# FFN loop of a hybrid retention/state-space block: five mixed pairs in place of four, and the down columns added to the residual by adding transfers

## The chip, the cores and the metric

One NeuronCore of one Trainium2 chip runs the whole program. The metric is the device time of one execution in microseconds. The kernel before takes 1094.08 us, the median of three runs (1093.38 to 1094.35).

## The reference

One encoder block on `x` (1 x 256 x 2048, float32): an RMSNorm, an input projection, eight retention heads, a diagonal state-space group, an output projection, and then the part that the change is in, a dense SwiGLU feed-forward layer with `D_FF` = 5632, a residual add and a last RMSNorm:

```python
h = rmsnorm(x, norm_ffn_g[l])
x = x + (jax.nn.silu(h @ w_gate[l]) * (h @ w_up[l])) @ w_down[l]
return rmsnorm(x, norm_final_g)
```

`h` is 256 x 2048, `w_gate` and `w_up` are 2048 x 5632, `w_down` is 5632 x 2048.

## The kernel before

**Split products.** Every float32 product is made of three fp32r matmuls. ScalarE copies a tile to an fp32r tile (`w_hi`, `mix_hi`), VectorE subtracts that from the source to get the rest (`w_lo`, `mix_lo`), and TensorE multiplies hi by hi, hi by lo and lo by hi. Each weight chunk is 512 KB, two blocks of 128 x 512, loaded by SyncE into a ring of six (`raw`, `raw_more`), and `w_hi`/`w_lo` hold four chunks (`SPL`).

**The FFN loop.** `D_FF` is cut into 11 groups of 512 columns (`FG`). The first group's gate and up products come ahead of the loop. The loop makes ten turns (`turn(j)`, `FG - 1`; the tenth is written out after the loop). A turn has 24 chunks (`TURN`). Chunks 0 to 15 are eight units of two chunks, one of `w_gate` and one of `w_up`, for group j + 1. Chunks 16 to 23 are the down product of group j: four output columns of 512, two chunks each. The products of the 11th group follow after the tenth turn as a tail.

**Units.** A unit multiplies 2 x 2 blocks of `h` (two token halves, two blocks of 128 channels) with 2 x 2 blocks of weights, and the eight block products can be had with seven. In a plain unit (`C`, `plain_unit`) TensorE makes eight products, 24 matmuls of 128 x 512. In a mixed unit (`S`, `mixed_unit`) it makes seven, 21 matmuls: nine on `w_hi`/`w_lo`, then twelve on four sums of weight blocks, `mix_hi`/`mix_lo`, ahead of which it waits for `mix_low`. `UNITS = "CSCSSCSC"` says which unit is which: units 1, 3, 4 and 6 are mixed. The results of a turn gather in seven banks of PSUM; VectorE sums them in `first_sums` and `last_sums`, and the silu, the product, a transpose (`turn_blocks`) and 16 small transfers of the GpSimd queue (`move`) bring the group's activations to `ffT_hi`/`ffT_lo` for the next turn's down product.

**What each queue does for a unit, in order.**
- ScalarE (`pair_high`): the high part of chunk c (`loop_high`, 1024 columns), of chunk c + 1 (1024 columns, in a mixed unit 512), and in a mixed unit `mix_high`, two copies of 1024 columns. `loop_high(c)` waits until TensorE is done with chunk c - 4; the first copy of `mix_high` waits until the mixed unit two before has been multiplied (`mix_free`).
- VectorE: in a mixed unit `mix_sums` (one op of 1024 columns, two dependent ones of 512), then `pair_low`: the low part of chunk c, of chunk c + 1 (in a mixed unit 512 columns), and `mix_low` of 2048 columns. `mix_sums` is one unit ahead only at the end of a turn, where it stands between the down adds.
- TensorE starts a unit when both low parts are there (`low_done`).

**Down columns.** Column `col` of the down product lands in banks 6 and 7 or 4 and 5. VectorE adds it to the residual `x2` in SBUF (`down_col`, L1381, 1024 columns) and counts `cols_added`; TensorE waits for that before it uses the banks again. At the end of a turn VectorE's order is: low parts of chunks 24 and 25 (unit 0 of the next turn), the add of column 2, `mix_sums` of unit 1, the add of column 3, `pair_low` of unit 1. ScalarE's is: high parts of 24, 25, 26, half of 27, `mix_high` of unit 1. GpSimd does nothing in the loop but `move`.

Of the kernel before, what the change touches and what calls it, by code (L numbers as in the profile page):

```python
# [28 lines left out]
P = 128  # L29
# [36 lines left out]
UNITS = "CSCSSCSC"  # L66
# [84 lines left out]
def build(nc, A, out):  # L151
# [20 lines left out]
    with ctx:  # L172
# [8 lines left out]
            [("ffT_hi", [P, 4, SEQ], F32R), ("ffT_lo", [P, 4, SEQ], F32R), ("ff_act", [P, TOK, NCOL], F32), ("h_sum", [P, 4, SEQ], F32)],  # L181
        )
        actB_hi, actB_lo, ffT_hi, ffT_lo, ff_act, h_sum = (
# [41 lines left out]
             ("sC_hi", [P, 4, 2, P], F32R), ("sC_lo", [P, 4, 2, P], F32R)],  # L225
        )
        s_plain = [[m["sC_hi"][:, i] for i in range(4)], [m["sC_lo"][:, i] for i in range(4)]]
# [12 lines left out]
            [("mix_hi", [P, 2, 4, NCOL], F32R), ("mix", [P, 4, NCOL], F32), ("s_sum", [P, 6, P], F32)],  # L240
            [("x_gain", [P, TOK, D_MODEL], F32)],
        )
        mix_hi, mix, s_sum = (m[k] for k in ("mix_hi", "mix", "s_sum"))
# [9 lines left out]
        for part, x in enumerate((m["sB_hi"], m["sB_lo"])):  # L253
            s_mixed[part] += [x[:, i] for i in range(2)]
        wbT, dec, sT = (m[k] for k in ("wbT", "dec", "sT"))
# [49 lines left out]
            "zT_ready sqT_ready ssm_hi ssm_lo sq_added ssq_mm ssq_ready cols_added last_added h2_mm h2_hi h2_lo x2_sq silu_ready ff_ready "  # L305
# [5 lines left out]
        d_cols_pool = [sem(f"d_cols_pool{i}") for i in range(COLS_MOVED)]  # L311
        d_last, d_last_pool = sem("d_last"), sem("d_last_pool")
# [52 lines left out]
        def column_combos(c):  # L365
            one = 2 * c if 2 * c in MIXED else 2 * c + 1
            return MIXED.index(one), PLAIN.index(4 * c + 1 - one), one - 2 * c
# [166 lines left out]
        def _(act):  # L534
# [35 lines left out]
            def combo_high(c):  # L570

                act.wait_ge(S["s_summed"], c + 1)
                i, k, _ = column_combos(c)
                nc.scalar.activation(s_mixed[0][i], s_sum[:, 0:4], ACT.Copy).then_inc(S["s_hi"], 1)
                nc.scalar.activation(s_plain[0][k], s_sum[:, 4:6], ACT.Copy).then_inc(S["s_hi"], 1)
# [253 lines left out]
            def x2_square(c):  # L829

                act.wait_ge(S["cols_added"], 5 + c)
# [72 lines left out]
            with act.Fori(0, FG - 2) as j:  # L904
                turn(j)
# [21 lines left out]
        def _(dve):  # L927
# [309 lines left out]
            def out_col_ret(c):  # L1237

                if c == 0:
                    dve.wait_ge(d_xres, 16)  # L1240
                dve.wait_ge(S["pe_done"], RET0 + 4 * (c + 1))
                cols = x2[:, :, NCOL * c:NCOL * (c + 1)]
                b0 = 2 * (c % 2)
                tt(cols, ps[:, b0:b0 + 2], cols, ALU.add).then_inc(S["cols_added"], 1)

            def out_col_ssm(c):
# [4 lines left out]
                dve.wait_ge(S["cols_added"], c + 1)  # L1251
# [3 lines left out]
                last.then_inc(S["cols_added"], 1)  # L1255
# [21 lines left out]
            def combos(c):  # L1277

                _, _, one = column_combos(c)
                pair = h_sum[:].rearrange("p (u k) (t s) -> p u k t s", u=2, t=TOK)  # L1280
                (a11, a21), (a12, a22) = ([pair[:, one, k, t] for t in range(TOK)] for k in range(2))
                plain = pair[:, 1 - one]
                dve.wait_ge(S["h_summed"], 3 * c + 1)
                if c:
                    dve.wait_ge(S["s_lo"], 2 * c)
                tt(s_sum[:, 0], a21, a22, ALU.add).then_inc(S["h_summed"], 1)
                tt(s_sum[:, 2], a21, a11, ALU.subtract)
                tt(s_sum[:, 4:6], plain[:, :, 0], plain[:, :, 1], ALU.subtract)
                dve.wait_ge(S["h_summed"], 3 * c + 2)
                tt(s_sum[:, 1], s_sum[:, 0], a11, ALU.subtract).then_inc(S["h_summed"], 1)  # L1290
                dve.wait_ge(S["h_summed"], 3 * c + 3)
                tt(s_sum[:, 3], a12, s_sum[:, 1], ALU.subtract).then_inc(S["s_summed"], 1)

            def combo_low(c):

                i, k, _ = column_combos(c)
                dve.wait_ge(S["s_hi"], 2 * c + 2)
                tt(s_mixed[1][i], s_sum[:, 0:4], s_mixed[0][i].bitcast(F32), ALU.subtract).then_inc(S["s_lo"], 1)
                tt(s_plain[1][k], s_sum[:, 4:6], s_plain[0][k].bitcast(F32), ALU.subtract).then_inc(S["s_lo"], 1)
# [19 lines left out]
            def mix_low(c, turn=None):  # L1319
# [3 lines left out]
                tt(mix_lo[:, q % 2], mix[:], mix_hi[:, q % 2].bitcast(F32), ALU.subtract).then_inc(S["mix_low"], 1)  # L1323
# [27 lines left out]
            def turn_column(c):  # L1351

                dve.wait_ge(S["cols_added"], 5 + c)
# [19 lines left out]

            def down_col(chunks, before, c):


                dve.wait_ge(S["pe_done"], chunks)
                dve.wait_ge(S["cols_added"], before)
                b0 = 6 - 2 * (c % 2)
                cols = x2[:, :, NCOL * c:NCOL * (c + 1)]  # L1380
                tt(cols, ps[:, b0:b0 + 2], cols, ALU.add).then_inc(S["cols_added"], 1)  # L1381
# [100 lines left out]
            def down_add(j, col):  # L1482
                down_col(j * TURN + (LOOP0 + 2 * GRP + 2 * col + 2), j * 4 + (col + 5), col)

            def turn(j, last=False):
# [12 lines left out]
                ff(j + 2)  # L1498
                if last:
                    loop_low(d + 4, j)  # L1500
                    turn_blocks(FG, (FG - 1) * MOVED)
                    down_add(j, 0)
                else:
                    down_add(j, 0)
                    loop_low(d + 4, j)
# [4 lines left out]
                down_add(j, 1)  # L1510
                if last:
                    loop_low(TURN, j)
                    loop_low(TURN + 1, j)
                    down_add(j, 2)
# [5 lines left out]
                    down_add(j, 3)  # L1520
                else:
                    pair_low(TURN, j)
                    down_add(j, 2)
                    mix_sums(TURN + 2, j)
                    down_add(j, 3)
# [6 lines left out]
            def add_col(col):  # L1532
# [3 lines left out]
                dve.wait_ge(S["cols_added"], 4 * (FG - 1) + col + 5)  # L1536
# [11 lines left out]
            def add_part(i):  # L1548
# [3 lines left out]
                if i == 4:  # L1552
                    dve.wait_ge(S["cols_added"], 4 * FG + 4)
# [44 lines left out]
        def _(pool):  # L1598
# [111 lines left out]
            pool.wait_ge(S["turned"], COLS_MOVED + FG)  # L1710
            pool.wait_ge(S["ffT_lo_ready"], FG - 1)
            move(pool, PAIRS[8:], ff_turned, ff_moved, d_last_pool)
# [22 lines left out]
        def _(pe):  # L1735
# [275 lines left out]
            def h2_transposes(c):  # L2011
                pe.wait_ge(S["cols_added"], 5 + c)
# [87 lines left out]
            for n in range(RET0, FFN0):  # L2100
                idx, i = divmod(n - RET0, 4)
                c, part = idx % 4, idx // 4
                if i == 0 and idx >= 2:
                    pe.wait_ge(S["cols_added"], idx - 1)
# [22 lines left out]
            def turn(j):  # L2127
                shared, own = {B_P2, B_P3, B_P4, B_P5}, {B_P1, B_P6, B_P7}
                for u in range(GRP):
# [13 lines left out]
                for c in range(2 * GRP, TURN):  # L2143
# [5 lines left out]
                    if k == 0 and col >= 2:  # L2149
                        pe.wait_ge(S["cols_added"], j * 4 + (7 + col))  # L2150
# [111 lines left out]
```

## Time and profile before

| what | value |
|---|---|
| median of three runs | 1094.08 us |
| the profiled execution's own time | 1094.19 us |
| its span | 1092.1 us |
| TensorE busy | 1080.7 us, 99% of the span |
| VectorE busy | 936.1 us, 86% |
| ScalarE busy | 601.1 us, 55% |
| GpSimd busy | 189.9 us, 17% |
| granted TensorE clock, mean | 0.998 of full speed |
| loop turns, length of one | ten, 62.8 us |

The profiled execution's time is 2.1 us above its span, since the span reaches from the first to the last instruction. Busy shares are means over stages; within the loop all turns look alike, so one turn can be read for all.

### The profile page before, as it was taken

The page shows a single profiled execution, that of the slowest core. Times are in us where ns is not written, and L with a number is a line of the kernel's source. Part 1 is how long each engine was busy: PE and PEld are TensorE (multiplying, and loading weights), DVE is VectorE, ACT ScalarE, POOL GpSimd, SP SyncE. Part 2 cuts the span into 40 slices and gives each one's busy share as a digit, 9 for nine tenths or more (in the row PEclk, how much of TensorE's full clock was granted, in tenths as well). Part 3 has the DMA queues.
Part 4 walks back from the last instruction along what each step waited for, and adds up shares of the span by engine and source line. Part 5 has one row for each costly group of instructions (what it writes and reads, how often), then busy time and mean ns, then how long its engine had stood idle before and what let it go on. Part 6 is the DMA issues. An engine that isn't in the chain of part 4 may idle for free.

```text
span 1092.1 us, 15574 instructions
## 1 busy us (share of the span) xinstructions
PE 1080.7 (99%) x5386; PEld 892.1 (82%) x5386; DVE 936.1 (86%) x1043; ACT 601.1 (55%) x738; POOL 189.9 (17%) x322
## 2 busy tenths in 40 slices
PE   9999999999999999999999999999999999999997
PEld 7878778888988888888888888888888888888886
DVE  7999998754875788989898998989899898989987
ACT  7569544445753565545555464655546465555544
POOL 7130143320100320311030302003030300303011
PEclk9999999999999999999999999999999999999999
DMA  9884588864665677666576666658566665757662
GB/s 360 286 232 147 179 235 242 268 191 150 212 218 187 205 221 229 214 206 212 197 230 220 185 228 204 201 191 241 200 210 214 207 206 182 229 192 231 214 213 113
DMA packets 123802, 232.18 MB, mean 213 GB/s; under 512 B 12016, under 2 KB 19568, under 8 KB 123120
## 3 DMA queue, kind: packets, MB, share of 16 engines
q1 hardware_dynamic: 113392, 215.10, 61.1%
q0 software_dynamic: 9952, 15.62, 5.4%
q10 hardware_dynamic: 416, 0.92, 0.2%
q8 instruction: 25, 0.41, 0.2%
q14 instruction: 17, 0.14, 0.0%
HBM read 218.09 MB, written 5.11 MB: 204 GB/s over the span
## 4 chain that ended last, share of the span: by engine, by line
PE 80%; DVE 13%; DMA 3%; issue 2%; ACT 1%; DVEq 0%; POOL 0%; SPq 0%; POOLq 0%; ACTq 0%
PE ps L1787 36%; PE ps L1751 31%; DVE w_lo L941 4%; PE ps L1778 3%; PE ps L1771 3%; PE ps L1775 3%; DMA raw<-in_w_in 2%; DVE w_lo L947 1%; DVE wb L1074 1%; DVE wb L1072 1%; ACT w_hi L544 1%; DVE wb_t L1073 1%; PE ps L2095 1%; PE ps L2096 1%; PE ps L2097 1%
## 5 line engine op out<-in xcount | busy, mean ns | idle before, releaser
L550 ACT ACTIVATE w_hi<-raw 128x1024 fp32r<-128x1024 f32 (+1 forms) x166 | 156.7, 955 | 191.2 <-PE ps L1787 117.7
L544 ACT ACTIVATE w_hi<-raw 128x1024 fp32r<-128x1024 f32 x135 | 142.7, 1060 | 154.0 <-DMA raw<-in_w_in 53.2
L941 DVE TENSOR_TENSOR w_lo<-raw,w_hi 128x1024 fp32r<-128x1024 f32 x136 | 163.8, 1220 | 63.7 <-ACT w_hi L544 63.1
L424 POOL DMA_DIRECT2D ff_moved<-ff_turned x184 | 97.0, 536 | 601.7 <-DVE ff_turned L1365 543.3
L947 DVE TENSOR_TENSOR w_lo<-raw,w_hi 128x1024 fp32r<-128x1024 f32 (+1 forms) x166 | 176.3, 1088 | 23.7 <-ACT w_hi L550 22.9
L550 ACT ACTIVATE w_hi<-raw_more 128x1024 fp32r<-128x1024 f32 x82 | 84.5, 1054 | 54.9 <-PE ps L1751 36.5
L947 DVE TENSOR_TENSOR w_lo<-raw_more,w_hi 128x1024 fp32r<-128x1024 f32 x82 | 97.4, 1218 | 8.4 <-ACT w_hi L550 8.4
L559 ACT ACTIVATE mix_hi<-mix 128x1024 fp32r<-128x1024 f32 x80 | 83.5, 1056 | 21.9 <-DVE mix L1312 15.2
L1323 DVE TENSOR_TENSOR mix_lo<-mix,mix_hi 128x2048 fp32r<-128x2048 f32 x40 | 91.4, 2285 | 0.0
L1751 PE MATMUL ps<-w_hi,ffT_hi 128*128 128x512 f32 x320 | 85.6, 389 | 0.0
L1751 PE MATMUL ps<-w_lo,ffT_hi 128*128 128x512 f32 x320 | 85.6, 389 | 0.0
L1751 PE MATMUL ps<-w_hi,ffT_lo 128*128 128x512 f32 x320 | 85.5, 389 | 0.0
L1751 PEld LDWEIGHTS ps<-w_hi,ffT_hi 128*128 128x128 f32 x320 | 60.1, 188 | 12.5
L1751 PEld LDWEIGHTS ps<-w_lo,ffT_hi 128*128 128x128 f32 x320 | 60.1, 188 | 12.5
L1751 PEld LDWEIGHTS ps<-w_hi,ffT_lo 128*128 128x128 f32 x320 | 60.1, 188 | 12.5
L1787 PE MATMUL ps<-w_hi,h2B_hi 128*128 128x512 f32 x160 | 52.8, 391 | 0.1
L1787 PE MATMUL ps<-w_lo,h2B_hi 128*128 128x512 f32 x160 | 52.9, 392 | 0.0
L1787 PE MATMUL ps<-w_hi,h2B_lo 128*128 128x512 f32 x160 | 52.9, 391 | 0.0
L1787 PE MATMUL ps<-w_lo,actA_hi 128*128 128x512 f32 x160 | 52.5, 389 | 0.0
L1787 PE MATMUL ps<-w_hi,actA_hi 128*128 128x512 f32 x160 | 52.5, 389 | 0.0
L1787 PE MATMUL ps<-w_hi,actA_lo 128*128 128x512 f32 x160 | 52.5, 389 | 0.0
L1312 DVE TENSOR_TENSOR mix<-raw 128x1024 f32<-128x1024 f32 x40 | 48.8, 1220 | 1.4 <-DMA raw<-in_w_up 0.9
(362 smaller groups left out, 2238.4 us busy)
## 6 DMA issues: line engine op xcount, KB each, us to landing
raw<-in_w_in SPq DMA_DIRECT2D x79, 512.0 KB, 5.4
raw<-in_w_gate SPq DMA_DIRECT2D x68, 512.0 KB, 3.9
raw<-in_w_up SPq DMA_DIRECT2D x68, 512.0 KB, 4.6
raw<-in_w_down SPq DMA_DIRECT2D x46, 512.0 KB, 4.1
raw_more<-in_w_down SPq DMA_DIRECT2D x42, 512.0 KB, 4.5
raw<-in_w_out SPq DMA_DIRECT2D x32, 512.0 KB, 4.1
raw_more<-in_w_gate SPq DMA_DIRECT2D x20, 512.0 KB, 4.5
raw_more<-in_w_up SPq DMA_DIRECT2D x20, 512.0 KB, 5.5
```

Source lines behind the costliest of these rows:

```text
L424: eng.dma_start(moved[32 * b:32 * b + 32, :, a].rearrange("p t k j -> p t (k j)"), turned[32 * a:32 * a + 32, b].rearrange("p t k j -> p t ...
L544: nc.scalar.activation(w_hi[:, n % SPL], raw[:, n % RAW], ACT.Copy).then_inc(S["high_done"], 1)
L550: nc.scalar.activation(w_hi[:, c % SPL, at], raw_of(c)[:, at], ACT.Copy).then_inc(S["high_done"], 1)
L559: nc.scalar.activation(mix_hi[:, q % 2, half_], mix[:, half_], ACT.Copy).then_inc(S["mix_high"], 1)
L941: tt(w_lo[:, n % SPL], raw[:, n % RAW], w_hi[:, n % SPL].bitcast(F32), ALU.subtract).then_inc(S["low_done"], 1)
L947: tt(w_lo[:, c % SPL, at], raw_of(c)[:, at], w_hi[:, c % SPL, at].bitcast(F32), ALU.subtract).then_inc(S["low_done"], 1)
L1312: tt(mix[:, 0:2], b12.unsqueeze(1).to_broadcast([P, 2, NCOL]), blocks[:, 0::3], ALU.subtract).then_inc(S["mix_step"], 1)
L1323: tt(mix_lo[:, q % 2], mix[:], mix_hi[:, q % 2].bitcast(F32), ALU.subtract).then_inc(S["mix_low"], 1)
L1751: ins = mm(ps[:, banks + t], blocks[k][kind == 1][:, tok], w[:, s, at], start=first and kind == 0 and k == 0, stop=last and kind == 2 and ...
L1771: mm(ps[:, banks + t], blocks[k][0][:, tok], w_hi[:, s, at], start=first and k == 0, stop=False)
L1775: mm(ps[:, banks + t], blocks[k][1][:, tok], w_hi[:, s, at], start=False, stop=False)
L1787: ends[bank] = mm(ps[:, bank], x[kind == 1], w[b], start=kind == 0 and bank in fresh, stop=kind == 2 and bank in done)
```

## The change

A fifth unit is mixed: `UNITS` becomes `"CSSSCSSC"`, so units 1, 2, 3, 5 and 6 are mixed. The down columns leave PSUM by another way: ScalarE copies each to one of two SBUF tiles (`column_out` to `col_a`/`col_b`), and the GpSimd queue adds it to `x2` with a transfer that accumulates (`accum_op=ALU.add`), one of 512 KB for each column. VectorE's `down_col` is gone. TensorE's waits for banks are on the copies (`col_done`). A copy waits until the add of two columns before has landed (`d_added`). The copies of columns 0, 1 and 2 stand behind the high parts of chunks 21, 23 and 25, the copy of column 3 ahead of the high part of chunk 26. The GpSimd queue issues a turn's `move`, then its four adds. Ahead of the loop, the combinations of `h` for the units (`combos`, `combo_low`) are made for five mixed units; the tiles are laid out for that, and the slot of `mix_hi`/`mix_lo` is the mixed unit's number in its turn, modulo two.

```diff
-UNITS = "CSCSSCSC"
+UNITS = "CSSSCSSC"
...
     def mix_high(c, turn=None):
...
-                        act.wait_ge(S["mix_free"], count(turn, NM, q))
-                    nc.scalar.activation(mix_hi[:, q % 2, half_], mix[:, half_], ACT.Copy).then_inc(S["mix_high"], 1)
+                        act.wait_ge(S["mix_free"], count(turn, NM, q + (NM % 2 and q == NM)))
+                    nc.scalar.activation(mix_hi[:, q % NM % 2, half_], mix[:, half_], ACT.Copy).then_inc(S["mix_high"], 1)
...
+            def column_out(j, col, first=False):
+
+                act.wait_ge(S["pe_done"], j * TURN + (LOOP0 + 2 * GRP + 2 * col + 2))
+                if not (first and col < 2):
+                    act.wait_ge(d_added[col % 2], j * 32 + 16 * (col // 2))
+                b0 = 6 - 2 * (col % 2)
+                nc.scalar.activation(col_out[col % 2][:], ps[:, b0:b0 + 2], ACT.Copy).then_inc(S["col_done"], 1)
...
-            def turn(j, last=False):
+            def turn(j, first=False, last=False):
                 for c in range(SPL, TURN + SPL):
+                    if c == TURN + 2:
+                        column_out(j, 3, first)
                     if c < 2 * GRP or c >= TURN and not last:
                         if c % 2 == 0:
                             pair_high(c, j)
                     else:
                         loop_high(c, j)
+                    if c in (2 * GRP + 5, 2 * GRP + 7, TURN + 1):
+                        column_out(j, (c - 2 * GRP - 5) // 2, first)
...
-            def down_col(chunks, before, c):
-
-
-                dve.wait_ge(S["pe_done"], chunks)
-                dve.wait_ge(S["cols_added"], before)
-                b0 = 6 - 2 * (c % 2)
-                cols = x2[:, :, NCOL * c:NCOL * (c + 1)]
-                tt(cols, ps[:, b0:b0 + 2], cols, ALU.add).then_inc(S["cols_added"], 1)
...
                     pair_low(TURN, j)
-                    down_add(j, 2)
                     mix_sums(TURN + 2, j)
-                    down_add(j, 3)
                     pair_low(TURN + 2, j)
...
             for j in range(FG - 1):
                 pool.wait_ge(S["turned"], j + (COLS_MOVED + 1))
                 move(pool, PAIRS, ff_turned, ff_moved, d_moved)
...
+                for col in range(4):
+                    pool.wait_ge(S["col_done"], 4 * j + 9 + col)
+                    pool.dma_start(x2[:, :, NCOL * col:NCOL * (col + 1)], col_out[col % 2][:], accum_op=ALU.add
+                                   ).then_inc(d_added[col % 2], 16)
+                    if j == FG - 2 and col == 0:
+                        pool.wait_ge(S["turned"], COLS_MOVED + FG)
+                        pool.wait_ge(S["ffT_lo_ready"], FG - 1)
+                        move(pool, PAIRS[8:], ff_turned, ff_moved, d_last_pool)
```

## Rows read from the trace of the kernel before

**Rows 1.** The page: busy time of each engine, and the DMA share in 40 slices.
```profile
PE 1080.7 (99%) x5386; PEld 892.1 (82%) x5386; DVE 936.1 (86%) x1043; ACT 601.1 (55%) x738; POOL 189.9 (17%) x322
...
DMA  9884588864665677666576666658566665757662
```
**Rows 2.** The chain that ended last, in order of time: start, length, what.
```profile
748.76 41.08 PE ps L1787 x180
789.84 21.76 PE ps L1751 x96
```
**Rows 3.** One turn as a window: length, busy time and instructions by engine, clock, DMA.
```profile
727.03:789.90 62.87, 62.87 (x277) 51.86 (x276) 56.92 (x54) 34.06 (x37) 8.40 (x16) 1.00 0.66 209
```
**Rows 4.** TensorE in order of time, units 0 and 1 of that turn.
```profile
748.59 0.62 PE L1787 MATMUL ps<-w_hi,actA_hi 128*128 128x512 f32 x2
...
754.03 0.62 PE L1787 MATMUL ps<-w_hi,actA_hi 128*128 128x512 f32 x2
...
756.07 0.84 PE L1787 MATMUL ps<-mix_hi,sA_hi 128*128 128x512 f32 x3
...
758.79 0.62 PE L1787 MATMUL ps<-w_hi,actA_hi 128*128 128x512 f32 x2
```
**Rows 5.** VectorE in order of time, the same turn: start, length, instruction, idle before.
```profile
748.70 0.69 DVE L1317 TENSOR_TENSOR mix<-raw,mix 128x512 f32<-128x512 f32 x1
749.31 1.22 DVE L1381 TENSOR_TENSOR x<-ps,x 128x1024 f32<-128x1024 f32 x1
750.45 1.82 DVE L947 TENSOR_TENSOR w_lo<-raw,w_hi 128x1024 fp32r<-128x1024 f32 x2
752.18 2.29 DVE L1323 TENSOR_TENSOR mix_lo<-mix,mix_hi 128x2048 fp32r<-128x2048 f32 x1
754.38 2.36 DVE L947 TENSOR_TENSOR w_lo<-raw_more,w_hi 128x1024 fp32r<-128x1024 f32 x2
...
759.24 1.82 DVE L947 TENSOR_TENSOR w_lo<-raw,w_hi 128x1024 fp32r<-128x1024 f32 x2
760.98 2.29 DVE L1323 TENSOR_TENSOR mix_lo<-mix,mix_hi 128x2048 fp32r<-128x2048 f32 x1
...
767.63 2.29 DVE L1323 TENSOR_TENSOR mix_lo<-mix,mix_hi 128x2048 fp32r<-128x2048 f32 x1
...
776.43 2.29 DVE L1323 TENSOR_TENSOR mix_lo<-mix,mix_hi 128x2048 fp32r<-128x2048 f32 x1
...
789.87 1.22 DVE L1336 TENSOR_TENSOR mix<-mix,ps 128x1024 f32<-128x1024 f32 x1 [2.53 <-PE ps L1787]
```
**Rows 6.** ScalarE in order of time, the column phase and the turn's start.
```profile
737.91 1.06 ACT L550 ACTIVATE w_hi<-raw_more 128x1024 fp32r<-128x1024 f32 x1 [1.66 <-PE ps L1751]
...
746.07 1.06 ACT L550 ACTIVATE w_hi<-raw 128x1024 fp32r<-128x1024 f32 x1 [1.66 <-PE ps L1751]
748.79 0.63 ACT L550 ACTIVATE w_hi<-raw 128x512 fp32r<-128x512 f32 x1 [1.66 <-PE ps L1751]
749.33 2.00 ACT L559 ACTIVATE mix_hi<-mix 128x1024 fp32r<-128x1024 f32 x2
```
**Rows 7.** The chain that ended last, in the first turn.
```profile
441.20 2.32 DVE w_lo L947 x2
...
452.68 1.83 DVE w_lo L947 x2
...
454.55 21.09 PE ps L1787 x90
```
**Rows 8.** ScalarE's groups by form: a copy of 1024 columns out of PSUM.
```profile
L678 ACT ACTIVATE uT<-ps 128x1024 f32<-128x1024 f32 x2 | 2.0, 1016 | 0.0
```
**Rows 9.** DMA issues: count, KB each, median us from issue to landing.
```profile
raw_more<-in_w_up SPq DMA_DIRECT2D x20, 512.0 KB, 5.5
...
u_scratch<-uT POOLq DMA_DIRECT2D x2, 512.0 KB, 5.1
```
**Rows 10.** The page: SyncE's DMA queue: packets, MB, share of the 16 engines' span.
```profile
q1 hardware_dynamic: 113392, 215.10, 61.1%
```

More of the change, by code:

```diff
@@ L224, in build @@
             [("below_h2B_hi_room", [P, VEC_COLS], F32), ("h2B_hi", [P, 8, SEQ], F32R), ("h2B_lo", [P, 8, SEQ], F32R),
-             ("sC_hi", [P, 4, 2, P], F32R), ("sC_lo", [P, 4, 2, P], F32R)],
+             ("sC_hi", [P, 3, 2, P], F32R), ("sC_lo", [P, 3, 2, P], F32R), ("sD_hi", [P, 4, P], F32R), ("sD_lo", [P, 4, P], F32R)],
         )
-        s_plain = [[m["sC_hi"][:, i] for i in range(4)], [m["sC_lo"][:, i] for i in range(4)]]
+        s_last = m["sD_hi"], m["sD_lo"]
+        s_plain = [[m[name][:, i] for i in range(len(PLAIN))] for name in ("sC_hi", "sC_lo")]
         y1A_hi, y1A_lo, y1B_hi, y1B_lo, cl, k_tab, decays, wb_t, x_in, h2B_hi, h2B_lo = (
@@ L239, in build @@
             [("zT", [P, 8, SEQ], F32), ("sqT", [P, 8, SEQ], F32), ("y1T", [P, 8, SEQ], F32)],
-            [("mix_hi", [P, 2, 4, NCOL], F32R), ("mix", [P, 4, NCOL], F32), ("s_sum", [P, 6, P], F32)],
+            [("mix_hi", [P, 2, 4, NCOL], F32R), ("mix", [P, 4, NCOL], F32), ("s_sum", [P, 8, P], F32)],
+            [("below_col_b", [P, 3 * 2048], F32), ("col_b", [P, TOK, NCOL], F32)],
             [("x_gain", [P, TOK, D_MODEL], F32)],
         )
+        col_out = (col_a, m["col_b"])
         mix_hi, mix, s_sum = (m[k] for k in ("mix_hi", "mix", "s_sum"))
@@ L254, in build @@
             s_mixed[part] += [x[:, i] for i in range(2)]
+        for part in range(2):
+            s_mixed[part].append(s_last[part][:])
         wbT, dec, sT = (m[k] for k in ("wbT", "dec", "sT"))
@@ L311, in build @@
         d_cols_pool = [sem(f"d_cols_pool{i}") for i in range(COLS_MOVED)]
+        d_added = [sem(f"d_added{i}") for i in range(2)]
         d_last, d_last_pool = sem("d_last"), sem("d_last_pool")
@@ L363, in mixed_pair, with combo_parts @@
             return c % TURN < 2 * GRP and c % TURN // 2 in MIXED
-        def column_combos(c):
-            one = 2 * c if 2 * c in MIXED else 2 * c + 1
-            return MIXED.index(one), PLAIN.index(4 * c + 1 - one), one - 2 * c
+        def combo_parts(c):
+            first, parts = 0, []
+            for u in (2 * c, 2 * c + 1):
+                width = 4 if u in MIXED else 2
+                to = [s_mixed[part][MIXED.index(u)] if u in MIXED else s_plain[part][PLAIN.index(u)] for part in range(2)]
+                parts.append((s_sum[:, first:first + width], to))
+                first += width
+            return parts
         def act_block(kb, part):
@@ L572, in combo_high @@
                 act.wait_ge(S["s_summed"], c + 1)
-                i, k, _ = column_combos(c)
-                nc.scalar.activation(s_mixed[0][i], s_sum[:, 0:4], ACT.Copy).then_inc(S["s_hi"], 1)
-                nc.scalar.activation(s_plain[0][k], s_sum[:, 4:6], ACT.Copy).then_inc(S["s_hi"], 1)
+                for sums, (hi, _) in combo_parts(c):
+                    nc.scalar.activation(hi, sums, ACT.Copy).then_inc(S["s_hi"], 1)
             def xh(r):
@@ L902, in turn @@
                                              ).then_inc(S["ffT_hi_ready"], 1)
-            with act.Fori(0, FG - 2) as j:
+            turn(0, first=True)
+            with act.Fori(1, FG - 2) as j:
                 turn(j)
@@ L1243, in out_col_ret @@
                 b0 = 2 * (c % 2)
-                tt(cols, ps[:, b0:b0 + 2], cols, ALU.add).then_inc(S["cols_added"], 1)
+                tt(cols, ps[:, b0:b0 + 2], cols, ALU.add).then_inc(S["col_done"], 1)
             def out_col_ssm(c):
@@ L1254, in out_col_ssm @@
                     last = stt(cols, ps[:, 2 * (c % 2) + t], rstd[:, R_SSM, t:t + 1], cols, ALU.mult, ALU.add)
-                last.then_inc(S["cols_added"], 1)
+                last.then_inc(S["col_done"], 1)
             def ff_first():
@@ L1277, in combos @@
             def combos(c):
-                _, _, one = column_combos(c)
                 pair = h_sum[:].rearrange("p (u k) (t s) -> p u k t s", u=2, t=TOK)
-                (a11, a21), (a12, a22) = ([pair[:, one, k, t] for t in range(TOK)] for k in range(2))
-                plain = pair[:, 1 - one]
-                dve.wait_ge(S["h_summed"], 3 * c + 1)
+                done = sum(1 + 2 * (u in MIXED) for u in range(2 * c)) - c
+                dve.wait_ge(S["h_summed"], done + 1)
                 if c:
@@ L1285, in combos @@
                     dve.wait_ge(S["s_lo"], 2 * c)
[L1286 to L1292, printed above, removed]
+                mixed = []
@@ new lines, in combos @@
+                for i, (sums, _) in enumerate(combo_parts(c)):
+                    if 2 * c + i in MIXED:
+                        a11, a21, a12, a22 = (pair[:, i, k, t] for k in range(2) for t in range(TOK))
+                        tt(sums[:, 0], a21, a22, ALU.add).then_inc(S["h_summed"], 1)
+                        tt(sums[:, 2], a21, a11, ALU.subtract)
+                        mixed.append((sums, a11, a12))
+                    else:
+                        last = tt(sums, pair[:, i, :, 0], pair[:, i, :, 1], ALU.subtract)
@@ L1294, in combo_low @@
+                for i, (sums, a11, _) in enumerate(mixed):
+                    dve.wait_ge(S["h_summed"], done + 2 + i)
+                    tt(sums[:, 1], sums[:, 0], a11, ALU.subtract).then_inc(S["h_summed"], 1)
+                for i, (sums, _, a12) in enumerate(mixed):
+                    dve.wait_ge(S["h_summed"], done + 2 + len(mixed) + i)
+                    last = tt(sums[:, 3], a12, sums[:, 1], ALU.subtract)
+                last.then_inc(S["s_summed"], 1)
             def combo_low(c):
-                i, k, _ = column_combos(c)
@@ L1297, in combo_low @@
                 dve.wait_ge(S["s_hi"], 2 * c + 2)
-                tt(s_mixed[1][i], s_sum[:, 0:4], s_mixed[0][i].bitcast(F32), ALU.subtract).then_inc(S["s_lo"], 1)
-                tt(s_plain[1][k], s_sum[:, 4:6], s_plain[0][k].bitcast(F32), ALU.subtract).then_inc(S["s_lo"], 1)
+                for sums, (hi, lo) in combo_parts(c):
+                    tt(lo, sums, hi.bitcast(F32), ALU.subtract).then_inc(S["s_lo"], 1)
             def mix_sums(c, turn=None):
@@ L1322, in mix_low @@
                 dve.wait_ge(S["mix_high"], count(turn, 2 * NM, 2 * q + 2))
-                tt(mix_lo[:, q % 2], mix[:], mix_hi[:, q % 2].bitcast(F32), ALU.subtract).then_inc(S["mix_low"], 1)
+                tt(mix_lo[:, q % NM % 2], mix[:], mix_hi[:, q % NM % 2].bitcast(F32), ALU.subtract).then_inc(S["mix_low"], 1)
             def first_sums(j):
```

43 lines of the change are left out of this document (17 added, 26 removed).

## The prediction

> **What bounds the kernel now.** I read the page first: TensorE is busy 99% of the span, VectorE 86% [rows 1]. Then the chain that ended last: in the loop it holds TensorE alone, 41.08 us for the 180 matmuls of the eight units and 21.76 us for the 96 of the four columns, turn after turn [rows 2]. So a turn lasts 62.84 us, and TensorE is never kept waiting. A mean busy share does not say how close the next engine is, so I took one turn as a window: VectorE has 56.9 us of work in 62.9, ScalarE 34.1, GpSimd 8.4 [rows 3]. VectorE has one idle stretch of note, 2.53 us ahead of `last_sums`, where it waits for TensorE [rows 5]. That is its whole lead at the end of the unit phase. The question is then not the total of a turn but when VectorE delivers each unit, and for that I read the two engines against each other in order of time.
>
> I count from T, the first matmul of unit 0, 748.59. TensorE starts unit 1 at T + 5.44, reaches its twelve mixed matmuls at T + 7.48 and starts unit 2 at T + 10.20 [rows 4]. So a plain unit is 5.44 us, a mixed one 4.76 (2.04 for nine matmuls, 2.72 for twelve). VectorE's pace for the same: after a mixed unit, a mixed one brings the next `mix_low` 6.65 us later (760.98 to 767.63); with a plain one between it is 8.80 us later (767.63 to 776.43, and 752.18 to 760.98) [rows 5]. So to VectorE a mixed unit costs 6.65 us and a plain one 2.15 to 2.3. VectorE loses 1.9 us of lead in a mixed unit and wins 3.2 in a plain one. The order CSCSSCSC alternates them; its last `mix_low` ends at 778.72, T + 30.1, and TensorE wants it at about T + 32.6.
>
> The first turn shows what happens with no lead: VectorE's low part ends at 454.51 and TensorE's unit starts at 454.55 [rows 7]. TensorE takes the work up 0.04 us after it is there.
>
> **What the change takes away.** On TensorE: three matmuls a turn, 3 x 0.227 = 0.68 us, 6.8 us in ten turns. On VectorE: four adds of 1.22 us, 1.14 apart, 4.6 us a turn, of which one stands in an important place: the add of column 3 at T + 0.72, ahead of `pair_low` of unit 1 [rows 5].
>
> **What it adds.** On VectorE the fifth mixed unit, 6.65 less about 2.3, 4.4 us a turn: its total stays as it was. On ScalarE: `mix_high`, two copies of some 1.0 us, less half a high part, and four copies out of PSUM. A copy of 1024 columns out of PSUM is 1.02 us [rows 8]. That makes ScalarE 40 us in a turn of over 62, and by its total it bounds nothing.
>
> **The place of column 3's copy.** Before, ScalarE makes the high part of chunk 26 at 746.07, 2.5 us ahead of T, since it needs only chunk 22 done. That of chunk 27 begins at 748.79, T + 0.20, `mix_high` at T + 0.74 and ends at T + 2.74 [rows 6]. VectorE is held by the add and its low parts and starts `mix_low` at T + 3.59 [rows 5]. Now the copy of column 3 stands ahead of chunk 26 and waits for the last column chunk, T + 0.20. Behind it are queued the high part of 26, half of 27, two mixes: 0.20, then 0.97 apart for 1024 columns and 0.54 for 512: 26 from T + 1.17, 27 from T + 2.14, the mixes from T + 2.68 to T + 4.69. VectorE waits for them with nothing else to do, since its sums for unit 1 are done (before, at 749.39 [rows 5]). Low 26 can start at T + 2.3, and `mix_low` of unit 1 starts at T + 4.73, 1.14 us later than before, though VectorE has an add less.
>
> **Then three mixed units in a row.** By the spacings above, `mix_low` starts and TensorE's times come out so (low parts end 0.08 after `mix_low` starts, `mix_low` ends 2.29 after it starts, TensorE takes up 0.04 later):
> - Unit 1: 4.73, ends 7.02; wanted at 7.48. No wait. TensorE ends the unit at 10.20.
> - Unit 2: 11.38. Low parts at 11.46, wanted at 10.20: TensorE waits 1.3 us, then 0.2 for the mix, and ends at 16.4.
> - Unit 3: 18.03. Low parts at 18.11, wanted at 16.4: 1.7 us, then 0.2, and the end is at 23.1.
> - Unit 4 (plain): there; TensorE ends at 28.5.
> - Unit 5: 26.83, mix at 29.12, wanted at 30.6. Ends at 33.3.
> - Unit 6: 33.48, mix ready at 35.81 with the 0.04, against a wish of 35.3. It waits about 0.4 in two parts.
> From there TensorE has 12 and 24 matmuls, 36 x 41.08/180 = 8.22 us, and starts the columns at T + 44.03 instead of T + 41.08: 2.95 us more a turn. The waits add up to 3.7; 0.68 saved comes off. VectorE is never idle between units 1 and 6; it is the whole chain. After unit 6 it has slack again (it reaches `last_sums` some 1.4 us early), and the column phase keeps its 21.76. Since each turn's chain starts anew from the copy at T, nothing is made good later.
>
> Nine turns have that start: 26.6 us. In the first, VectorE starts the sums of unit 3 today after the plain unit 2, whose low parts start at 441.20 [rows 7]; now unit 2's sums start there. Low parts 2.6 later, `mix_low` at 445.5, then 6.65, 8.80, 6.65: unit 6's starts at 467.6, ends at 469.9, and the columns start at 478.2. Today that is 454.55 + 21.09 = 475.64 [rows 7]. 2.6 us. Sum: 1094.19 + 26.6 + 2.6 = 1123.4. The profiled execution is 0.1 above the median, so 1123.3 us.
>
> **Edits that I cost at nothing.** The combinations ahead of the loop for two mixed units in one column group are some 1 us of VectorE work, 20 us ahead of the loop, where VectorE follows TensorE with idle stretches; uncovered it would be 1 us once. `move` starts behind the four adds, at about T + 2, takes 8.4 us of GpSimd's queue [rows 3] and lands near T + 15; its reader, `ffT_high`, comes after the high part of chunk 15, near T + 35. The tail's waits on the last adds come over 10 us after those are issued.
>
> **The adding transfer.** No row of before shows one. The nearest is the GpSimd queue's 512 KB copy, 5.1 us to landing [rows 9]. Below, I take 5.1: it reads its target as well, so it is no quicker. Above, three times that, 15.3, for two reads and a write, one after the other. What it may take: column 1 is copied after the high part of chunk 23 (737.91, 11.1 us into the column phase [rows 6]), so until +13.1; the copy of column 3 wants its add landed at +21.96. That leaves 8.9 us; columns 0 and 2 have 9.8. I take 6 to 7, nearer the lower end, as a 2 KB packet takes 94 ns of one engine (61.1% of 16 x 1092.1 us over 113392 packets [rows 10]) and an add has 16 of them for each engine, 1.5 us, or 3 with the second read. Then the adds are hidden. Every us over 8.9 delays the chain of nine turns: 9 us in all. The weight loads have 5.5 us to landing and are issued about 13 us ahead [rows 9]; the adds raise the DMA share from 0.66 to about 0.8 [rows 3]. The Trainium skill (DMA: Bandwidth & Descriptors, Anatomy of one DMA) fits 2.0 us plus bytes by 436e3 for a GpSimd transfer, an estimate of 3.2 us here against the row's 5.1; by the page as by the row the add would be hidden. The same page's Rules for kernel authors say that an accumulate reads its destination and writes it later; if that doubles the row, 10.2 us, the rule is rival 1 and the time is 1135. No run here shows it yet.
>
> **Rivals.**
> 1. The adds land late and hold up the copy of column 3 on ScalarE, and with it everything behind. At 10.2 us it is 1.3 us a turn, 1123.3 + 12 = 1135; at 15.3, 58 us more, 1181. For it: a busy DMA; against it: 16 packets for each engine. Chance 0.18.
> 2. Faster: VectorE keeps up, and the turn shortens by 0.68 us to 62.16: 1094.1 - 6.8 = 1087.3. For it: by totals VectorE gives 4.6 us and takes 4.4. It decides at unit 6: its `mix_low` has to end at T + 32, 3.8 us earlier than my chain, so it needs a mixed unit in 5.7 us and not 6.65. Against it: all such rows of the turn are back to back, so no slack is in the 6.65. Chance 0.08.
> 3. Only the copy's place or only the run of three costs anything, and TensorE loses 1 to 2 us a turn: 1105 to 1118. Chance 0.10. That it comes out level, within 0.2% (2.2 us, about what a measurement of this kernel can tell from no change), needs a loss equal to the 0.68: 0.02.
> My forecast has 0.62, with a range of its own of 1120 to 1127. For 8 in 10 I reach up into rival 1 and a little into rival 3: 1116 to 1137. Faster 0.08, same 0.02, slower 0.90.
>
> **What would show it.** In the changed kernel's turn: a length of about 65.8 us; TensorE idle before L1787's matmuls and put down to VectorE, some 3.7 us a turn, above all ahead of units 2 and 3; VectorE back to back from unit 1's `mix_low` to unit 6's; 1.1 to 1.2 us more from T to the first `mix_low`; the column phase still 21.8 us. Rival 1 would show as ScalarE waiting for a DMA ahead of the copies of columns 2 and 3. I am wrong if VectorE is idle in the unit phase, or if the column phase grows.

## The result and the profile after

The changed kernel takes 1134.3 us, the median of four runs (1132.85 to 1135.36), against 1093.73 us before: a ratio of 1.037 (95% interval 1.0352 to 1.0388), 40.6 us slower. The forecast was 1123.3 us: the way and the reason are those that the trace shows, and 11 us are missing.

The page of the changed kernel, busy times and the DMA share in 40 slices. TensorE's share falls from 99% to 96%. VectorE's falls from 86% to 83% with the same 936 us of work. So both wait more. In the loop the DMA share is up [rows 1].

```profile
PE 1088.6 (96%) x5356; PEld 881.9 (78%) x5356; DVE 935.9 (83%) x1046; ACT 649.6 (57%) x798; POOL 238.8 (21%) x362
...
DMA  9883688854665856686785968678596877859675
```

The chain that ended last, one turn of the loop: start, length, what. Before, it was TensorE alone [rows 2]. Now it goes from TensorE's columns to ScalarE at the turn's start, through VectorE, and comes back to TensorE only at unit 3.

```profile
945.60 21.77 PE ps L1769 x96
968.32 1.57 ACT w_hi L564 x2
971.82 2.31 DVE mix_lo L1355
978.48 2.29 DVE mix_lo L1355
983.39 1.83 DVE w_lo L973 x2
985.27 26.11 PE ps L1805 x111
1011.38 21.77 PE ps L1769 x96
```

The same turn as a window, to be held against [rows 3]: 65.78 us for 62.87, VectorE's work the same, ScalarE 39 us for 34, TensorE busy 63.33 of 65.78.

```profile
945.73:1011.51 65.78, 63.33 (x275) 50.79 (x274) 56.83 (x54) 38.96 (x43) 13.43 (x20) 1.00 0.78 232
```

T is here 967.20, the first matmul of unit 0:

```profile
967.20 0.62 PE L1805 MATMUL ps<-w_hi,actA_hi 128*128 128x512 f32 x2
```

ScalarE in order of time at T, which answers to [rows 6]: the copy of column 3 first, the high parts of chunks 26 and 27 behind it, then unit 1's mixes.

```profile
967.40 1.03 ACT L889 ACTIVATE col_b<-ps 128x1024 f32<-128x1024 f32 x1 [3.46 <-PE ps L1769]
968.32 1.57 ACT L564 ACTIVATE w_hi<-raw 128x1024 fp32r<-128x1024 f32 x2
969.79 2.00 ACT L573 ACTIVATE mix_hi<-mix 128x1024 fp32r<-128x1024 f32 x2
```

VectorE's `mix_low` of units 1, 2, 3 and 5, which answers to [rows 5]. They start at T + 4.62, 11.28, 17.93 and 26.73; the forecast's timetable has 4.73, 11.38, 18.03 and 26.83.

```profile
971.82 2.29 DVE L1355 TENSOR_TENSOR mix_lo<-mix,mix_hi 128x2048 fp32r<-128x2048 f32 x1 [0.59 <-ACT mix_hi L573]
...
978.48 2.28 DVE L1355 TENSOR_TENSOR mix_lo<-mix,mix_hi 128x2048 fp32r<-128x2048 f32 x1
...
985.13 2.29 DVE L1355 TENSOR_TENSOR mix_lo<-mix,mix_hi 128x2048 fp32r<-128x2048 f32 x1
...
993.93 2.28 DVE L1355 TENSOR_TENSOR mix_lo<-mix,mix_hi 128x2048 fp32r<-128x2048 f32 x1
```

TensorE at the start of units 2 and 3, T + 11.42 and T + 18.07: it is idle, and the low part of VectorE ends the wait.

```profile
978.62 0.73 PE L1805 MATMUL ps<-w_hi,actA_hi 128*128 128x512 f32 x2 [1.06 <-DVE w_lo L973]
...
985.27 0.73 PE L1805 MATMUL ps<-w_hi,actA_hi 128*128 128x512 f32 x2 [1.39 <-DVE w_lo L973]
```

**Where the other 11 us are.** I split the span at VectorE's `last_sums`, which starts with each turn's columns. Before, the first and the tenth of them, with the end at 1092.1:

```profile
475.68 1.22 DVE L1336 TENSOR_TENSOR mix<-mix,ps 128x1024 f32<-128x1024 f32 x1 [2.53 <-PE ps L1787]
...
1041.23 1.22 DVE L1336 TENSOR_TENSOR mix<-mix,ps 128x1024 f32<-128x1024 f32 x1 [2.47 <-PE ps L1787]
```

After, with the end at 1131.9:

```profile
480.90 1.22 DVE L1368 TENSOR_TENSOR mix<-mix,ps 128x1024 f32<-128x1024 f32 x1 [1.63 <-PE ps L1805]
...
1077.51 1.22 DVE L1368 TENSOR_TENSOR mix<-mix,ps 128x1024 f32<-128x1024 f32 x1 [1.56 <-PE ps L1805]
```

So 5.2 us come up to the first columns, 31.1 in the nine turns that follow, 3.5 in the tail, 39.8 in all. The forecast had 2.6, 26.6 and nothing.

The nine turns last 66.39, 66.02, 66.33, 66.68, 67.53, 66.08, 65.79, 65.78 and 66.00 us. The forecast's turn is there as the floor; in most of the others a transfer is late. ScalarE in the longest of them: the copy of column 2, then 5.21 us of waiting for the add of column 1 before it may copy column 3. With the add on time the copy starts 21.8 us after the columns (967.40 for 945.60, above). The columns of this turn start at 746.20, so the copy is 1.7 us late, and by 1.7 us the turn is longer than 65.8.

```profile
763.52 1.01 ACT L889 ACTIVATE col_a<-ps 128x1024 f32<-128x1024 f32 x1
769.74 1.03 ACT L889 ACTIVATE col_b<-ps 128x1024 f32<-128x1024 f32 x1 [5.21 <-DMA x<-col_b]
```

The chain in that turn holds that add, 10.12 us from its issue:

```profile
746.20 10.89 PE ps L1769 x48
...
759.54 10.12 DMA x<-col_b
```

Six of the nine turns have a wait of this kind, 25.0 us in all. Most of that is no loss: 3.46 us of waiting, for TensorE's last column chunk, stand ahead of this copy in a turn whose add is on time as well. The excess is 4.3 us.

DMA issues from 540 to 980 us, count, KB each, median us to landing: the adds take 7.8 to 8.2 us in the median, the quickest of all forty 5.7, the slowest 13.0, which is in the tail. Only the add of column 1 has a narrow window. In the nine turns it takes 8.3 to 10.1 us. The six of 8.7 us and more are waited for, the three of 8.3 to 8.5 are not.

```profile
x<-col_a POOLq DMA_DIRECT2D x14, 512.0 KB, 7.8
...
x<-col_b POOLq DMA_DIRECT2D x14, 512.0 KB, 8.2
```

In the tail, the chain stands on a load of `w_down` that lands 15.4 us after its issue; the last two adds, the 1 MB load of `g_final` and five weight loads are all issued within 6 us there.

```profile
1097.25 15.40 DMA raw<-in_w_down
1112.65 0.02 issue
1112.67 1.07 ACT w_hi L564
```

### The profile page after: what moved, and what is told of

The parts are those of the page before. It is cut to its first block, busy times and chain, and to the rows that moved or that the text cites. A ratio compares the mean times of both kernels' runs of the same rounds, so it can differ in the third digit from the quotient of the medians.

```text
span 1131.9 us, 15719 instructions
## 1 busy us (share of the span) xinstructions
PE 1088.6 (96%) x5356; PEld 881.9 (78%) x5356; DVE 935.9 (83%) x1046; ACT 649.6 (57%) x798; POOL 238.8 (21%) x362
## 3 DMA queue, kind: packets, MB, share of 16 engines
q0 software_dynamic: 20832, 36.59, 15.9%
## 4 chain that ended last, share of the span: by engine, by line
PE 55%; DVE 21%; DMA 10%; ACT 6%; issue 5%; SPq 1%; ACTq 0%; DVEq 0%; POOL 0%; POOLq 0%
PE ps L1805 24%; PE ps L1769 18%; DMA x<-col_b 5%; DVE w_lo L967 4%; DVE mix_lo L1355 4%; PE ps L1796 3%; PE ps L1789 3%; DVE w_lo L973 3%; PE ps L1793 3%; DVE mix L1344 2%; DMA raw<-in_w_in 2%; ACT w_hi L564 1%; DMA raw<-in_w_down 1%; DVE mix L1347 1%; ACT mix_hi L573 1%
## 5 line engine op out<-in xcount | busy, mean ns | idle before, releaser
L973 DVE TENSOR_TENSOR w_lo<-raw,w_hi 128x1024 fp32r<-128x1024 f32 (+1 forms) x166 | 180.8, 1120 | 59.0 <-ACT w_hi L564 59.0
L573 ACT ACTIVATE mix_hi<-mix 128x1024 fp32r<-128x1024 f32 x100 | 105.0, 1059 | 93.9 <-DVE mix L1344 80.5
L438 POOL DMA_DIRECT2D ff_moved<-ff_turned x184 | 102.5, 866 | 80.0 <-DVE ff_turned L1397 79.5
L1355 DVE TENSOR_TENSOR mix_lo<-mix,mix_hi 128x2048 fp32r<-128x2048 f32 x50 | 114.3, 2285 | 5.3 <-ACT mix_hi L573 5.3
L1725 POOL DMA_DIRECT2D x<-col_a x20 | 24.4, 1222 | 444.6 <-ACT col_a L889 439.4
L973 DVE TENSOR_TENSOR w_lo<-raw_more,w_hi 128x1024 fp32r<-128x1024 f32 x82 | 87.4, 1087 | 12.1 <-ACT w_hi L564 7.1
L564 ACT ACTIVATE w_hi<-raw_more 128x1024 fp32r<-128x1024 f32 x82 | 75.4, 950 | 36.5 <-PE ps L1769 26.2
L1805 PE MATMUL ps<-w_hi,actA_hi 128*128 128x512 f32 x120 | 41.6, 415 | 28.2 <-DVE w_lo L973 28.2
L1805 PEld LDWEIGHTS ps<-w_hi,actA_hi 128*128 128x128 f32 x120 | 21.0, 190 | 40.4 <-DVE w_lo L973 37.5
L1789 PE MATMUL ps<-w_hi,actA_hi 128*128 128x512 f32 x160 | 44.4, 399 | 1.1 <-ACT w_hi L555 1.1
```

The costliest lines, as they stand in the source:

```text
L438: eng.dma_start(moved[32 * b:32 * b + 32, :, a].rearrange("p t k j -> p t (k j)"), turned[32 * a:32 * a + 32, b].rearrange("p t k j -> p t ...
L564: nc.scalar.activation(w_hi[:, c % SPL, at], raw_of(c)[:, at], ACT.Copy).then_inc(S["high_done"], 1)
L573: nc.scalar.activation(mix_hi[:, q % NM % 2, half_], mix[:, half_], ACT.Copy).then_inc(S["mix_high"], 1)
L973: tt(w_lo[:, c % SPL, at], raw_of(c)[:, at], w_hi[:, c % SPL, at].bitcast(F32), ALU.subtract).then_inc(S["low_done"], 1)
L1355: tt(mix_lo[:, q % NM % 2], mix[:], mix_hi[:, q % NM % 2].bitcast(F32), ALU.subtract).then_inc(S["mix_low"], 1)
L1789: mm(ps[:, banks + t], blocks[k][0][:, tok], w_hi[:, s, at], start=first and k == 0, stop=False)
```

## The experiments

Every ratio is against runs of the kernel before that were made on the same chip (medians 1095.09 us for the first four kernels, 1094.18 us for the last four).

**Columns alone.** The changed kernel with four mixed pairs:

```diff
-UNITS = "CSSSCSSC"
+UNITS = "CSCSSCSC"
```

> The changed kernel with the old order of units, CSCSSCSC: the columns leave PSUM by ScalarE and the adding transfers, four pairs are mixed. The forecast's theory (the start of VectorE's chain and the run of three mixed units set the turn): the chain starts at T + 4.7 in place of T + 3.6, unit 4's low part is there at T + 20.3 against a wish of T + 20.4 and unit 6's mix at T + 31.3 against T + 32.6, so the turn stays at 62.9 to 63.2 us; with late adds in some turns and some 3.5 us in the tail, 1095 to 1101 us. The rival (the copies and the adding transfers are what costs): most of the 40 us remain, 1120 us or more.

1105.13 us, ratio 1.0082 (1.0056 to 1.0109). This is above the first range by 4 us and far below the rival's. Turns of 62.85 to 64.54 us: over before, 7.3 us come in the nine turns, 1.4 up to the first columns, 3.6 in the tail. Where the adds are on time the turn is the one of before (62.85, 62.89), so the later start by itself costs nothing with four pairs. It only eats the lead, and a late add is then paid for. ScalarE in one turn, 5.13 us of waiting for an add:

```profile
691.39 1.03 ACT L886 ACTIVATE col_b<-ps 128x1024 f32<-128x1024 f32 x1 [5.13 <-DMA x<-col_b]
```

**Pairs alone.** Five mixed pairs, the columns added by VectorE in the old places:

```diff
-                    if c == TURN + 2:
-                        column_out(j, 3, first)
...
                     pair_low(TURN, j)
+                    down_add(j, 2)
                     mix_sums(TURN + 2, j)
+                    down_add(j, 3)
                     pair_low(TURN + 2, j)
```

> Five mixed pairs in the order CSSSCSSC, and the down columns added by VectorE as in the kernel before. The forecast's theory: VectorE's chain starts at T + 3.59 and needs 28.75 us to unit 6's mix_low, whose end at T + 34.67 and 36 matmuls give the columns at T + 42.9, so a turn of 64.65 us, 1.8 over before; with 5 us in the stages up to the first columns, as in the changed kernel, and nothing in the tail: 1113 to 1119 us, which is quicker than the change as a whole. The rival (the adds on VectorE are a burden that the change rightly takes off, and the five pairs need that): 1134 us or more. A third view, that totals decide (VectorE 61.3 us in a turn of 62.2): about 1092 us.

1115.3 us, ratio 1.0175 (1.0155 to 1.0195), the first theory's range; the other two views fall. Eight of the nine turns last 64.71 to 64.75 us, where 64.65 was expected. The tail is 50.8 us, as before. One turn as a window: VectorE has 61.07 us of work in 64.72, and in spite of those 4.2 us more the turn is shorter than the change's.

```profile
609.31:674.03 64.72, 63.27 (x275) 50.79 (x274) 61.07 (x57) 35.54 (x39) 8.41 (x16) 1.00 0.62 202
```

Columns alone cost 10.0 us and pairs alone 20.2, the change 40.6. Most of the 10 us that neither half has is the later start of VectorE's chain, which costs nothing with four pairs and 1.06 us a turn with five (65.78 for 64.72), nine times.

**Column 3's copy behind unit 1.**

```diff
-                    if c == TURN + 2:
-                        column_out(j, 3, first)
                     if c < 2 * GRP or c >= TURN and not last:
...
+                    if c == TURN + 2:
+                        column_out(j, 3, first)
```

> The changed kernel with the copy of column 3 behind the high parts and the mixes of unit 1 on ScalarE, in place of ahead of them. The forecast's theory: mix_low of unit 1 starts at T + 2.8 in place of T + 4.7, unit 6's ends at T + 33.8, the turn is 63.85 us in place of 65.8 and more, and an add that lands up to 2.5 us late costs nothing: 1094 + 9 x 1.0 + 5 + 3.5 = about 1112 us. The rival (the run of three mixed units alone costs all, the copy's place nothing): 1130 us or more.

1113.57 us, ratio 1.0157 (1.0134 to 1.0181). Eight turns of 63.91 to 63.97 us (63.85 expected); the adds are as slow as in the changed kernel (medians 7.7 and 8.4 us), and no turn is longer for them. The tail is 56.0 us, 5.2 over before. So the place of one copy was worth 1.9 us a turn, and what the late adds cost besides. ScalarE around T: the half high part of chunk 27, the mixes, and only then the copy.

```profile
692.98 0.63 ACT L564 ACTIVATE w_hi<-raw 128x512 fp32r<-128x512 f32 x1 [1.66 <-PE ps L1769]
693.52 1.99 ACT L573 ACTIVATE mix_hi<-mix 128x1024 fp32r<-128x1024 f32 x2
695.42 1.00 ACT L889 ACTIVATE col_b<-ps 128x1024 f32<-128x1024 f32 x1
```

**Unit 1's mix ahead of the turn.** The same, and on ScalarE:

```diff
-                        if c % 2 == 0:
+                        if c == TURN + 2:
+                            mix_high(c, j)
+                            loop_high(c, j)
+                            loop_high(c + 1, j, slice(NCOL, CK))
+                        elif c % 2 == 0:
                             pair_high(c, j)
```

On VectorE:

```diff
-                    pair_low(TURN, j)
+                    loop_low(TURN, j)
                     mix_sums(TURN + 2, j)
-                    pair_low(TURN + 2, j)
+                    loop_low(TURN + 1, j)
+                    mix_low(TURN + 2, j)
+                    loop_low(TURN + 2, j)
+                    loop_low(TURN + 3, j, slice(NCOL, CK))
```

> As the copy of column 3 behind unit 1, and besides, at the end of a turn, VectorE makes the sums of unit 1 between the low parts of chunks 24 and 25, ScalarE makes unit 1's mixes ahead of the high parts of 26 and 27, and VectorE makes mix_low ahead of their low parts. Nothing is left out. The forecast's theory: the sums of unit 2 start at about T + 2.5 in place of T + 7.0, 4.5 us earlier, which is more than the 3.8 that TensorE waits, so the turn is TensorE's own 62.2 us: 1094 - 6 + 5 in the first turn + 3.5 in the tail = about 1096 us. The rival (TensorE's waits come from contention or from VectorE's total): 1110 us or more.

1101.17 us, ratio 1.0053 (1.0032 to 1.0073), 5 us above the forecast and far from the rival's. The turn is 62.7 us, and the chain is TensorE alone again:

```profile
752.28 40.93 PE ps L1812 x177
793.21 21.76 PE ps L1776 x96
```

So VectorE's lateness explains all of the loop's 3 us a turn. What is left of the gain is 0.15 us a turn where 0.68 was counted on: 177 matmuls take 40.93 us against 41.08 for 180 [rows 2]. In four places, at the starts of units 3 and 6 and of their mixed matmuls, the next matmul starts 0.11 us later than the usual pace, 0.44 us in all, which is nearly the difference. The turn of before has no such gap. The first part (479.83 for 475.68) and the tail (54.3 for 50.8 us) are much as in the changed kernel.

**Plain transfers.** They write over the residual and do not add to it, so the residual is left out of the result:

```diff
-                    pool.dma_start(x2[:, :, NCOL * col:NCOL * (col + 1)], col_out[col % 2][:], accum_op=ALU.add
+                    pool.dma_start(x2[:, :, NCOL * col:NCOL * (col + 1)], col_out[col % 2][:]
```

> The changed kernel with plain transfers of the same 512 KB from the column tiles over the residual in place of adding ones: the down product of the ten loop turns replaces the residual and is not added to it. If reading the target and adding is what makes the add slow, landing falls from 7.8 us (longest 13.0) to the 5 to 6 us of the GpSimd queue's other 512 KB copy, ScalarE never waits for a transfer ahead of a column's copy, and every turn is 65.8 us: some 1128 to 1131 us against 1134 of the change. If the transfer's size beside the weight loads is what counts, landing and time stay as they are, 1133 to 1136 us.

1125.16 us, ratio 1.0287 (1.027 to 1.0304). Eight turns of 65.77 to 65.82 us, no wait of ScalarE for a transfer, the tail 51.5 us. At the same 512 KB, it is the adding that makes the transfers late. The time is 3 us below the range and 9 us below the change. Of the profile's 9.3 us, 4.3 are in the nine turns and 2.9 in the tail; 2.1 come up to the first columns, before any column is added, and are none of the adds' doing. Landing, medians from 540 to 980 us:

```profile
x<-col_a POOLq DMA_DIRECT2D x14, 512.0 KB, 6.3
...
x<-col_b POOLq DMA_DIRECT2D x14, 512.0 KB, 5.0
```

**Adds of half the size.** One token half of each column is added, the other is left out:

```diff
-                    pool.dma_start(x2[:, :, NCOL * col:NCOL * (col + 1)], col_out[col % 2][:], accum_op=ALU.add
+                    pool.dma_start(x2[:, 0, NCOL * col:NCOL * (col + 1)], col_out[col % 2][:, 0], accum_op=ALU.add
```

> The changed kernel with adding transfers of half the size: only the first token half of each down column is added in the ten loop turns. The forecast's theory with late adds on top: all turns 65.8 us (4.5 us less in all), the tail 1 to 3 us shorter as less stands beside its weight loads, so 1127 to 1130 us. What stays over before is VectorE's chain, 27 us in nine turns and 5 us up to the first columns. The rival (the adds' presence on the DMA engines slows the whole loop): below 1115 us.

1125.85 us, ratio 1.0282 (1.0265 to 1.0299), 1 us below the range. Eight turns take 65.77 to 65.82 us and the tail 50.8 us, that of before. With adds on time, the forecast's turn stands eight times in a row. The part up to the first columns is 6.3 us longer than before, the most of any profile.

**A run of four.**

```diff
-UNITS = "CSSSCSSC"
+UNITS = "CSCSSSSC"
```

> The changed kernel with the units in the order CSCSSSSC: a run of four mixed units at the end in place of a run of three at the start. If VectorE's chain from unit 1's mix_low to unit 6's, 4 x 6.65 + 2.15 = 28.75 us, is what counts, the order within it does not matter, the turn stays at 65.8 us and the time at 1132 to 1136 us; TensorE's waits only move to units 4 to 6. If the length of a run is what counts, the turn grows by at least one more wait of 1.7 us, 1145 us or more; if a run hurts only at the start, it falls below 1125 us.

1134.75 us, ratio 1.0371 (1.0344 to 1.0398), the time of the change. Turns whose add is on time: 65.78, 65.79. So these two orders of the five mixed units between units 1 and 6 make no difference, and the run of four costs no more than the run of three. That fits a cost by the chain's start and its sum.

**Pairs alone, unit 1's mix ahead.** Without adding transfers; ScalarE makes unit 1's mixes ahead of the high parts of chunks 26 and 27, as in the kernel with unit 1's mix ahead of the turn. On VectorE, against the changed kernel:

```diff
-                    pair_low(TURN, j)
+                    loop_low(TURN, j)
                     mix_sums(TURN + 2, j)
-                    pair_low(TURN + 2, j)
+                    loop_low(TURN + 1, j)
+                    down_add(j, 2)
+                    mix_low(TURN + 2, j)
+                    loop_low(TURN + 2, j)
+                    loop_low(TURN + 3, j, slice(NCOL, CK))
+                    down_add(j, 3)
```

> Five mixed pairs, VectorE's adds as in the kernel before, and at the end of a turn unit 1's sums, mixes and mix_low ahead of its low parts, the add of column 3 last. The turn goes from 64.7 us to TensorE's own 62.2 to 62.7 if VectorE's column phase, 20.0 + 2.2 + 1.1 us of work in 21.8, does not run over; it does by some 1.5 us, of which TensorE may feel up to 1. So a turn of 62.5 to 63.7 us, no cost in the tail, 4.2 us up to the first columns: 1094 to 1106 us, 1098 the likeliest. If VectorE's total were of no weight, 1092 us.

1101.35 us, ratio 1.0073 (1.0055 to 1.009), inside the range. The turns take 63.03 to 63.73 us, the tail 50.8. VectorE's column phase is now full, and a late load is felt: the two turns in which VectorE waits for one, 0.52 and 0.64 us, take 63.6 and 63.7 us, the other seven 63.0 to 63.2. One of the two waits:

```profile
748.71 1.23 DVE L1330 TENSOR_TENSOR mix<-raw 128x1024 f32<-128x1024 f32 x1 [0.52 <-DMA raw<-in_w_up]
...
752.45 1.22 DVE L1398 TENSOR_TENSOR x<-ps,x 128x1024 f32<-128x1024 f32 x1
753.58 2.28 DVE L1341 TENSOR_TENSOR mix_lo<-mix,mix_hi 128x2048 fp32r<-128x2048 f32 x1
```

No version beats the kernel before. With five pairs the part up to the first columns costs 3 to 6 us in every profile, and the best turn gives back 0.15 us, nine times.

## Why the prediction was right or wrong

- **What bounds the kernel.** Right. With VectorE's lateness taken away, the chain is TensorE alone again.
- **The late start of VectorE's chain.** Right: 1.03 us later (T + 4.62 for T + 3.59) where 1.14 was worked out. Moving the copy gave 1.9 us a turn.
- **Its length.** Right: every `mix_low` within 0.11 us of the timetable, the first column's matmul at T + 44.02 where 44.03 was worked out, turns of 65.8 us as forecast wherever the adds were on time. Of the 3.7 us of waits, the matmul rows put 2.4 down to VectorE, ahead of units 2 and 3; the 0.4 at unit 6 are two starts of 0.11 us over the usual pace. The words "three mixed units in a row" said more than the sum did. The sum holds only the start and 28.75 us for the units between; a run of four at the other end gave the same turn.
- **The adds hidden.** This step failed. I took 6 to 7 us to landing with 8.9 us allowed for column 1. Its add took 8.3 to 10.1 us, and from 8.7 up it was waited for, so the window was right and the landing was not. Rival 1 came true on top of the forecast, at less than its price of 12 us: 4.5 us in the nine turns (0.2 of them in the last, which is as much longer in the profiles without a late transfer). Not foreseen were 3.5 us in the tail, where I had only asked whether the adds are waited for and not what their traffic does to the loads beside them. With half-size adds both are gone, with plain transfers the first and 2.9 us of the second.
- **The sentence from the Trainium skill** (DMA: Bandwidth & Descriptors, Rules for kernel authors: an accumulate reads its destination and writes it later) pointed the right way. The trace agrees that adding has a price: the adding transfer lands in 7.8 to 8.2 us in the median and the plain one in 5.0 to 6.3. For the add of column 1 it was less than the doubling to 10.2 that I gave the rival (8.3 to 10.1), so the cost is spread over six turns and not paid in each. The 3.2 us that the page's fit gives was met by no adding transfer here; the quickest took 5.7.
- **Edits at nothing.** The part up to the first columns came out 5.2 us longer and not 2.6, and 2.4 us of the difference lie ahead of the forecast's own timetable. The load of unit 1's chunk waits for a slot of the ring, which VectorE's last low part ahead of the loop frees, and VectorE starts the sums of unit 1 when it has landed. In the changed kernel the load began at 429.50 for 428.0 and took 4.93 us for 4.03:

```profile
429.50 4.93 DMA raw<-in_w_up
434.52 1.24 DVE mix L1344
```

  The sums' start before, and in the kernel with plain transfers, whose code ahead of the loop is that of the change:

```profile
432.12 1.23 DVE L1312 TENSOR_TENSOR mix<-raw 128x1024 f32<-128x1024 f32 x1 [0.94 <-DMA raw<-in_w_up]
```

```profile
432.40 1.23 DVE L1344 TENSOR_TENSOR mix<-raw 128x1024 f32<-128x1024 f32 x1 [0.85 <-DMA raw<-in_w_up]
```

  From the sums to the first columns it is 46.4 us in both kernels with five pairs and 43.6 before: 2.8 us, where the forecast had 2.6. What comes on top is 2.4 us in the changed kernel, 0.3 with plain transfers, 1.3 with the pairs alone (sums at 433.45) and up to 3.5. Part of it is the combinations of `h`. Counted from VectorE's `h2B_lo` near 395 us, the last low part ahead of the loop starts 31.2 and 31.4 us later in the two kernels with four pairs and 32.0 to 32.4 us later in all with five. So the combinations cost about 1 us once, the price that I had named for work that is uncovered and then put at nothing. The rest differs from profile to profile: the load takes 3.9 to 5.4 us, and the stages ahead run 0.6 us early to 2.5 us late. No run tells why. `move` behind the adds cost nothing, as said.
- **TensorE's saving.** 0.68 us a turn is the worth of three matmuls at the mean pace; at best 0.15 came. The forecast's sum does not hang on it, as VectorE's chain sets the turn; rival 2 and the hope behind the change do.
- **The sum.** 29.2 forecast; 39.8 in the trace. The difference is 2.6 us in the first turn, 4.5 in the nine turns, nearly all from late adds, and 3.5 in the tail. The measured 1134.3 us lies outside my forecast's own 1120 to 1127. It lies inside 1116 to 1137 because that range reached up into rival 1, and there luck has a part: the first turn and the tail, 6 of the 11 us, are no part of rival 1.

## What to carry to other kernels

When an engine is near the bound, its total for a loop turn says little: lay out when each piece is wanted and when it is there, from one turn's rows, and look for the first place where the producer is held. An operation that waits for the end of a phase should stand behind everything that the next phase needs first, on every queue. Work that is moved to a transfer is not gone: give it its window in us, take the slow end of its landing for that, and count what it does to loads that are waited for at the same time.

## What the runs showed of the hardware

**An adding transfer of 512 KB in SBUF costs the DMA engines about twice a plain one.** The GpSimd DMA queue on the page, packets, MB and share of 16 engines' span; first the changed kernel:

```profile
q0 software_dynamic: 20832, 36.59, 15.9%
```

Then the kernel with plain transfers:

```profile
q0 software_dynamic: 15712, 36.59, 10.2%
```

Before, the queue has 9952 packets, 15.62 MB and 5.4%. Taking that off, 40 adds have 272 packets each and 48 us of engine time (15.9% of 16 x 1131.9 us less 5.4% of 16 x 1092.1, by 40), 3.0 us on 16 engines; a plain transfer has 144 packets and 22 us, 1.4 on 16 engines. The half-size add has 144 packets as well and takes 24 us of engine time (10.6% of 16 x 1125.3 us). So a packet of an add takes 0.17 to 0.18 us whether 512 or 256 KB are added, and these runs do not separate the second read from the doubled number of packets. GpSimd is busy 1.2 us for issuing an add and 0.73 us for a plain transfer.

**ScalarE copies 1024 columns out of PSUM in 1.01 us** (the mean of the forty column copies), as quickly as within SBUF, where the copies of the mixes take 1.06 us.
